# A hybrid attention and linear-recurrence layer: the recurrence's instruction order per direction, merged gate operations, and the layer norm's moments from two accumulating operations

## The edit

- The loops over n are split at n = 20 on PE, ACT and DVE, and each part has an order of its own. The bodies become helper functions.
- On ACT the gate of unit z now comes before the transposed keys of n and the decays of u; before, it came after them. On DVE, from n = 20 on, state (n) and scan (z) come before the keys' and queries' products of u. Before, the order was products of u, masked scores of n, state of n, scan of z.
- The gate chain works in place in `X`; the keys' decay goes to `X`, the queries' decay to `Y1`.
- The running totals of the scan's ends get a column per segment, so the copy of the carry falls away. Values' evacuation uses another order of banks.
- RMS norm and output gate: the half logarithm of the mean square is added to the gate's logarithm on DVE, and one exponential on ACT serves both. Gain and gate are applied in one operation.
- Output projection: both halves go to the two banks of `PV[0]`, and one DVE operation over 1,024 columns adds the residual and sums the row. ACT squares the row with an accumulated sum and makes the variance from both sums. The two statistics, the aggregate and the shift on DVE fall away. The key-value product of n >= 20 goes to `PR[0]`.

The diff, cut to its core. The lines removed from the loops of ACT and DVE are those printed above. The helpers of which only the call is shown (`ofevac`, `qevach`, `square`, `ogate`, `kprod`, `qprod`, `scored`) hold the old operations with the tiles changed as said.

```diff
-    BKV, BY1 = PV[0][:, 0, :], PV[0][:, 1, :]
+    BY = PV[0]
     BT, BA = PV[1][:, 0, :], PV[1][:, 1, :]
     BV, BO = PR[0][:, :], PR[1][:, :]
+    def bkv(n):
+        return PV[0][:, 0, :] if n < 20 else BV
...
             def ssmat(n):
-                x = loc(n) - 16
-                e.wait_ge(S["asq"], x)
+                e.wait_ge(S["asq"], loc(n) - 16)
                 if n + 1 < 40:
                     e.wait_ge(S["vat"], loc(n + 1))
                 e.matmul(BA, lhsT=ONESF[:, :], rhs=RS[:, :], start=True, stop=True).then_inc(S["pSS"], 1)
...
+                if k > 0:
+                    e.wait_ge(S["vr"], k)
...
+            for n in range(-2, 20):
+                z, o = n + 2, n - 1
+                zblk(z)
+                if n >= 0:
+                    tmat(n)
+                    vblk(4 + n)
+                else:
+                    vblk(2 * n + 4)
+                    vblk(2 * n + 5)
+                if o >= 0 and unit(o)[3]:
+                    omat(o)
+                if z < 20 and unit(z)[3]:
+                    qhblk(z)
+                if n >= 0:
+                    kvmat(n)
+            for n in range(20, 45):
                 z, o, k = n + 2, n - 1, n - 29
-                here = 0 <= n < 40
-                if 0 <= o < 40 and unit(o)[3]:
-                    omat(o)
-                if here:
-                    tmat(n)
+                bo = 20 <= o < 40 and unit(o)[3]
                 if z < 40:
                     zblk(z)
-                if here:
+                if o < 40 and unit(o)[3]:
+                    omat(o)
+                if bo:
+                    ghblk(o)
+                if n < 40:
+                    tmat(n)
                     kvmat(n)
-                if z < 20 and unit(z)[3]:
-                    qhblk(z)
-                if n < 0:
-                    vblk(2 * n + 4)
-                    vblk(2 * n + 5)
-                if here and n < 20:
-                    vblk(4 + n)
-                if here and n >= 20 and unit(n)[3]:
-                    ghblk(n)
-                if 20 <= o < 40 and unit(o)[3]:
+                if bo:
                     ssmat(o)
                 if 0 <= k < 16:
-                    yhalf(k, 0)
-                    yhalf(k, 1)
...
+            def fgate(z):
+                d, g, h, local = unit(z)
+                x = X[z % 2][:, 1:513]
+                e.wait_ge(S["pz"], z + 1)
+                if z >= 2:
+                    e.wait_ge(S["vke"], z - 1)
+                e.activation(out=x, in_=BZ, func=AF.Exp, scale=-1.0, bias=dc(D_NZ + 4 * d + h)).then_inc(S["ae"], 1)
+                e.wait_ge(S["ae"], z + 1)
+                e.activation(out=x, in_=x, func=AF.Ln, bias=dc(D_ONE)).then_inc(S["al1"], 1)
+                e.wait_ge(S["al1"], z + 1)
+                e.activation(out=SIG[z % 2][:, :], in_=x, func=AF.Exp, scale=-1.0).then_inc(S["asg"], 1)
+                e.wait_ge(S["asg"], z + 1)
+                e.activation(out=x, in_=SIG[z % 2][:, :], func=AF.Ln, scale=dc(D_OML + 4 * d + h), bias=dc(D_LB + 4 * d + h)).then_inc(S["alf"], 1)
+            def ket(n):
+                e.wait_ge(S["pT"], n + 1)
+                if n >= 2:
+                    e.wait_ge(S["pKV"], n - 1)
+                e.activation(out=KET[n % 2][:, :], in_=BT, func=AF.Identity).then_inc(S["aket"], 1)
+            def decay(u):
+                d, g, h, local = unit(u)
+                e.wait_ge(S["vsu"], u + 1)
+                e.activation(out=X[u % 2][:, 1:513], in_=Y1[u % 2][:, :], func=AF.Exp, scale=-1.0 if d == 0 else 1.0).then_inc(S["akx"], 1)
+                if local:
+                    e.wait_ge(S["akx"], u + 1)
+                    e.activation(out=Y1[u % 2][:, :], in_=Y1[u % 2][:, :], func=AF.Exp, scale=1.0 if d == 0 else -1.0).then_inc(S["aqx"], 1)
+                e.wait_ge(S["vps"], u + 1)
+                if u >= 2:
+                    e.wait_ge(S["vst"], 4 * (u - 1))
+                    if loc(u - 2) > 0:
+                        e.wait_ge(S["gs"], 2 * loc(u - 2))
+                e.activation(out=CM[u % 2][:, :], in_=PSM[u % 2][:, :], func=AF.Exp).then_inc(S["acm"], 1)
...
+            def meansq(o):
+                x = loc(o) - 16
+                e.wait_ge(S["pSS"], x)
+                e.activation(out=RS[:, :], in_=BA, func=AF.Ln, scale=1.0 / 128.0, bias=dc(D_RE)).then_inc(S["alns"], 1)
+            def oscale(o):
+                x = loc(o) - 16
+                e.wait_ge(S["vad"], x)
+                e.activation(out=GE[o % 2][:, :], in_=GE[o % 2][:, :], func=AF.Exp, scale=-1.0).then_inc(S["ags"], 1)
+            def rowsq(k):
+                e.wait_ge(S["vr"], k + 1)
+                e.activation(out=QS[:, 3, 0:2, :].rearrange("p a c -> p (a c)"), in_=LNB[k % 4][:, :], func=AF.Square,
+                             accum_out=MV[k % 2][:, 2:3]).then_inc(S["ass"], 1)
+            def moments(k):
+                v = MV[k % 2]
+                e.wait_ge(S["ass"], k + 1)
+                e.wait_ge(S["vmn"], k + 1)
+                e.activation(out=v[:, 3:4], in_=v[:, 1:2], func=AF.Identity, scale=v[:, 0:1], bias=v[:, 2:3]).then_inc(S["alv"], 1)
+                e.wait_ge(S["alv"], k + 1)
+                e.activation(out=v[:, 4:5], in_=v[:, 3:4], func=AF.Ln, scale=1.0 / DM, bias=dc(D_LE)).then_inc(S["alnv"], 1)
+                e.wait_ge(S["alnv"], k + 1)
+                e.activation(out=v[:, 14:15], in_=v[:, 4:5], func=AF.Exp, scale=-0.5).then_inc(S["arsv"], 1)
+                e.wait_ge(S["arsv"], k + 1)
+                e.activation(out=v[:, 15:16], in_=v[:, 1:2], func=AF.Identity, scale=v[:, 14:15]).then_inc(S["anm"], 1)
+            def rnorm(k):
+                v = MV[k % 2]
+                e.wait_ge(S["anm"], k + 1)
+                e.activation(out=LNB[k % 4][:, :], in_=LNB[k % 4][:, :], func=AF.Identity, scale=v[:, 14:15], bias=v[:, 15:16]).then_inc(S["arn"], 1)
+            for n in range(-2, 20):
+                z, u, o = n + 2, n + 1, n - 1
+                fgate(z)
+                if n >= 0:
+                    ket(n)
+                if u >= 0:
+                    decay(u)
+                if o >= 0 and unit(o)[3]:
+                    ofevac(o)
+                if z < 20 and unit(z)[3]:
+                    qevach(z)
+            for n in range(20, 46):
                 z, u, o, k = n + 2, n + 1, n - 1, n - 30
...
+                bo = 20 <= o < 40 and unit(o)[3]
+                if z < 40:
+                    fgate(z)
+                if n < 40:
+                    ket(n)
+                if u < 40:
+                    decay(u)
+                if o == 19:
+                    ofevac(o)
+                if bo:
+                    square(o)
                 if 0 <= k < 16:
...
+                    rowsq(k)
+                if bo:
+                    ogate(o)
                 if 0 <= k < 16:
-                    e.wait_ge(S["vnm"], k + 1)
-                    e.activation(out=LNB[k % 4][:, :], in_=LNB[k % 4][:, :], func=AF.Identity, scale=MV[k % 2][:, 14:15],
-                                 bias=MV[k % 2][:, 15:16]).then_inc(S["arn"], 1)
+                    moments(k)
+                if bo:
+                    meansq(o)
+                    oscale(o)
+                if 0 <= k < 16:
+                    rnorm(k)
...
+            def kprod(u):
...
+            def osum(o):
+                _, g, h, _ = unit(o)
+                x = loc(o) - 16
+                e.wait_ge(S["pO"], loc(o))
+                if x > 2:
+                    e.wait_ge(S["voh"], x - 2)
+                e.tensor_tensor(out=O32[o % 2][:, :], in0=BO, in1=OF[:, g - 1, h, :], op=ALU.add).then_inc(S["vo"], 1)
+            def addlog(o):
+                x = loc(o) - 16
+                e.wait_ge(S["alns"], x)
+                e.wait_ge(S["agl"], x)
+                e.scalar_tensor_tensor(out=GE[o % 2][:, :], in0=RS[:, :], scalar=0.5, in1=GE[o % 2][:, :],
+                                       op0=ALU.mult, op1=ALU.add).then_inc(S["vad"], 1)
+            def ogated(o):
+                _, g, h, _ = unit(o)
+                x = loc(o) - 16
+                e.wait_ge(S["ags"], x)
+                e.scalar_tensor_tensor(out=GE[o % 2][:, :], in0=BQ, scalar=cc(C_GH + h), in1=GE[o % 2][:, :],
+                                       op0=ALU.add, op1=ALU.mult).then_inc(S["vgt2"], 1)
+                e.wait_ge(S["vgt2"], x)
+                if 4 - g >= 2 and h == 0:
+                    e.wait_ge(S["pY"], 4 * (3 - g))
+                e.scalar_tensor_tensor(out=OH[(4 - g) % 2][:, h, :], in0=O32[o % 2][:, :], scalar=cc(C_GAIN + h), in1=GE[o % 2][:, :],
+                                       op0=ALU.mult, op1=ALU.mult).then_inc(S["voh"], 1)
+            def resid(k):
+                v, b = MV[k % 2], LNB[k % 4]
+                e.wait_ge(S["pY"], k + 1)
+                e.wait_ge(S[f"xn{k % 4}"], 16 * (k // 4 + 1))
+                if k >= 2:
+                    e.wait_ge(S["arn"], k - 1)
```

(129 more changed lines are left out.)

199 lines of the change are left out of this document (26 added, 173 removed).

## What the kernel has to compute

```python
def hgrn2_forget(z, lb_logits, layer):
    ...
    f = lb + (1.0 - lb) * jax.nn.sigmoid(z)
    return jnp.log(f), 1.0 - f

    # hgrn2_chunk_scan, one chunk
    b = jnp.cumsum(gc, axis=2)
    o_inter = jnp.einsum('bhtd,bhde->bhte', qc * jnp.exp(b), S)
    a = jnp.einsum('bhtd,bhtsd,bhsd->bhts', qc, jnp.exp(diff), kc)
    o_intra = jnp.einsum('bhts,bhse->bhte', a, vc)
    S = jnp.exp(b_last[:, :, 0, :, None]) * S + jnp.einsum('bhsd,bhse->bhde', kc * jnp.exp(b_last - b), vc)

    # hybrid_layer, after both mixers
    o_h = (o_fwd + o_bwd).transpose(0, 2, 1, 3)
    o_h = o_h * lax.rsqrt(jnp.mean(jnp.square(o_h), axis=-1, keepdims=True) + RMS_EPS)
    o_h = o_h.reshape(B, T, D_HG) * hg_norm_gain.astype(jnp.float32)
    o_h = o_h.astype(x.dtype) * jax.nn.silu(g_h)
    y = jnp.einsum('bte,ed->btd', jnp.concatenate([o_a, o_h], axis=-1), w_out) + b_out
    r = (DEEPNORM_ALPHA * x + y).astype(jnp.float32)
    mu = jnp.mean(r, axis=-1, keepdims=True)
    var = jnp.mean(jnp.square(r - mu), axis=-1, keepdims=True)
    r = (r - mu) * lax.rsqrt(var + LN_EPS) * ln_gain.astype(jnp.float32) + ln_bias.astype(jnp.float32)
```

## Where the time went without the edit

| quantity | value |
|---|---|
| time, median of 3 runs (lowest, highest) | 665.3 us (665.03, 668.91) |
| profiled execution: its own time, span of its slowest core | 663.77 us, 662.2 us |
| PE, DVE, ACT, POOL busy over the span | 78%, 72%, 64%, 29% |
| PE, DVE, ACT busy in 340 to 375 us (forward, output units) | 30.39, 27.63, 26.63 of 35 us |
| the same in 520 to 560 us (backward, with layer norm) | 35.75, 35.38, 28.79 of 40 us, granted clock 0.86 |
| the same in 640 to 662 us, with POOL | 7.40, 8.41, 5.21, POOL 18.41 of 22 us |
| gate's four ACT operations (L620, L622, L624, L626), mean | 688, 722, 630, 815 ns |
| decays on ACT (L582, L584, L590); transposed keys on ACT (L595) | 621, 630, 189 ns; 581 ns |
| keys' product (L850), queries' product (L856), masked scores (L866) on DVE | 920, 790, 680 ns |
| state on DVE (L819), four per unit; sum of the scan's ends (L784), subtraction (L789), pair sums (L793), carry copy (L798) | 347, 172, 425, 156, 154 ns |
| layer norm on DVE: two residuals (L902, L827), two statistics (L907, L830), aggregate (L832), shift (L878) | 681, 677, 695, 694, 209, 616 ns |
| output norm's ACT operations: square (L607), logarithm (L648), exponential (L650) | 630, 673, 630 ns |
| gate's matmuls of one pass of 8 (L215, into ps) and output projection (L448) | 512 columns each |

### Profiler output for the unedited kernel

One profiled execution on the slowest core, in us unless ns is written; L12 is line 12 of the kernel. 1 busy time (PEld: TensorE's weight loads), 2 busy tenths in 40 slices (PEclk: granted clock), 3 DMA queues, 4 the chain that ended last, 5 costly groups with the idle time before them and its releaser, 6 DMA issues.

```text
span 662.2 us, 11921 instructions; the slowest of 8 cores (656.2 to 662.2 us)
## 1 busy us (share of the span) xinstructions
PE 516.9 (78%) x3488; PEld 242.8 (37%) x3488; DVE 475.9 (72%) x840; ACT 422.7 (64%) x679; POOL 194.3 (29%) x142
## 2 busy tenths in 40 slices
PE   0889699889987667888888875676887879787791
PEld 0334244445444323444444432233333333343230
DVE  1223068998989866777777776687789888888572
ACT  2345387787876345776777765688877677765331
POOL 6000003221222310033222230021105644456577
PEclk9989899999998798999999998688899798798796
DMA  9999939520315840000000009001101122112233
GB/s 134 155 184 183 199 89 184 112 104 9 113 58 120 124 68 1 1 1 1 1 2 1 2 1 187 6 1 64 65 2 63 65 96 97 65 64 97 96 132 123
DMA packets 29663, 50.81 MB, mean 77 GB/s; under 512 B 1440, under 2 KB 23584, under 8 KB 29472
## 3 DMA queue, kind: packets, MB, share of 16 engines
q0 software_dynamic: 19808, 17.83, 19.8%
q1 hardware_dynamic: 9792, 32.22, 14.3%
HBM read 56.86 MB, written 8.39 MB: 99 GB/s over the span
## 4 chain that ended last, share of the span: by engine, by line
ACT 27%; PE 23%; DVE 22%; issue 16%; DMA 5%; POOL 3%; ACTq 1%; DVEq 1%; another core or an unknown queue 1%; POOLq 0%
PE pr L215 11%; DMA xt<-xT 5%; ACT y L622 4%; DVE y L774 4%; PE ps L215 4%; ACT sig L624 3%; ACT x L620 3%; ACT x L626 3%; DVE rb L721 2%; DVE p L713 2%; PE pr L448 2%; ACT x L582 2%; PE pv L289 2%; DVE y L789 2%; ACT px L546 2%
## 5 line engine op out<-in xcount | busy, mean ns | idle before, releaser
L215 PE MATMUL ps<-xt,w 128*128 128x512 bf16 x576 | 149.4, 406 | 0.2 <-ACT x L620 0.2
L215 PE MATMUL pr<-xt,w 128*128 128x512 bf16 x384 | 94.3, 393 | 4.8 <-DMA w<-w_in 4.8
L934 POOL TENSOR_TENSOR rb<-tg,rb 128x512 f32<-128x512 f32 x16 | 30.3, 1895 | 186.5 <-DVE rb L721 186.5
L215 PEld LDWEIGHTS ps<-xt,w 128*128 128x128 bf16 x576 | 54.7, 103 | 62.9 <-issue 15.2
L980 POOL TENSOR_TENSOR s<-yr,cm 128x384 bf16<-128x384 f32 x32 | 26.5, 828 | 166.8 <-DVE yr L819 166.8
L215 PE MATMUL pr<-w,xs 128*128 128x512 bf16 x160 | 39.4, 411 | 21.8 <-DMA w<-w_in 17.2
L995 POOL TENSOR_TENSOR lnb<-lnb,lnp 128x1024 f32<-128x1024 f32 x16 | 41.2, 2577 | 50.7 <-ACT lnb L653 50.7
L721 DVE RECIPROCAL rb<-pv 128x256 f32<-128x256 f32 x32 | 55.8, 1745 | 0.0
L976 POOL TENSOR_SCALAR s<-yc,cm 128x128 bf16<-128x128 f32 x32 | 39.0, 1219 | 54.6 <-ACT cm L590 54.6
L215 PEld LDWEIGHTS pr<-xt,w 128*128 128x128 bf16 x384 | 35.1, 100 | 47.8 <-issue 12.9
L546 ACT ACTIVATE px<-ps 128x928 f32<-128x928 f32 (+1 forms) x48 | 46.5, 970 | 7.9 <-PE ps L265 7.9
(11 more groups left out here) (112 smaller groups left out, 1074.6 us busy)
## 6 DMA issues: line engine op xcount, KB each, us to landing
stg<-tab SPq DMA_DIRECT2D x12, 896.0 KB, 5.1
w<-w_in POOLq DMA_DIRECT2D x8, 1024.0 KB, 14.5
lnb<-xN SPq DMA_DIRECT2D x16, 512.0 KB, 3.4
out<-lnb SPq DMA_DIRECT2D x16, 512.0 KB, 2.6
xt<-xT POOLq DMA_DIRECT2D x4, 1024.0 KB, 30.0
xt<-xT POOLq DMA_DIRECT2D x4, 512.0 KB, 11.7
w<-w_out POOLq DMA_DIRECT2D x2, 1024.0 KB, 15.1
vx<-vx SPq DMA_DIRECT2D x16, 120.0 KB
```

The source lines that it names most:

```text
L215: ins = e.matmul(out, lhsT=lhs(k), rhs=rhs(k), start=(k == 0), stop=(k == 7))
L934: e.tensor_tensor(out=RB[u % 2][:, :], in0=TG[u % 3][:, :], in1=RB[u % 2][:, :], op=ALU.mult).then_inc(S["gpr"], 1)
```

## A guess before measuring

The prediction took a loop of waits through ACT and DVE, not one engine's sum, to bound the recurrence. It summed 665 + 13 + 3 + 12 + 1 = 694 us, shaded to 690 for overlapping waits, range 672 to 706.

## Timing with the edit

Change in run time: +3.4%.

The kernel after takes 690.0 us (median of 4 runs, 684.0 to 690.6) against 665.2 us (median of 4, 663.8 to 668.9): the ratio is 1.034 with a 95% interval of 1.027 to 1.042. It is slower by 25 us. The profiled execution took 690.6 us, its slowest core 689.1 us.

The account below looks back on a forecast made before the run.

Parts of the forecast that it names:

- Backward halo: First backward units: a longer loop up to the keys' product takes 9.4 us instead of 6.45; five units lose 13 us.
- The loop as it was before: Backward halo in the kernel before: gate, scan, decay and keys' product make one unit 6.45 us.
- Backward with output: The next five backward units, without layer norm: each 0.5 us longer by the added logarithm, 3 us more.
- Layer-norm iterations: Backward units with layer norm: a second loop makes 13.33 us into 15 us; nine lose about 1.3 us each, 12 in all.
- Forward direction: Forward units: the loop stays near 7.6 us, no change.
- The tail: End of the kernel: POOL bounds it, and it comes 1 us later for the square.
- The other side: Whole kernel: ACT and PE hide the waits, DVE's savings and a tighter forward loop give 645 us; faster by over 1% 0.14.
- the two backward loops: Loops of waits in the backward halo, 9.4 us a unit, and in the layer-norm iterations, 15 us each.

## Afterwards

### Why the prediction was right in its sum and wrong in several of its terms

The main cause of the slower kernel is the backward part's order. On ACT the gate of the unit two ahead stands in front of the transposed keys, the decays and the square of the present units, and DVE and PE have orders that fit. With the order of the kernel before put back on all three engines for the backward part, and every merged operation kept, the kernel took 663.7 us, against 690.0 after the change and 665.2 before: 26.3 us, as much as the loss of 24.8 and a little more. That run keeps the 10.5 us that the forward order gained, and loses them again mostly where the two orders meet (7 us) and in the tail (4 us). Which of ACT's and PE's orders is needed for the loss was not run; DVE's alone, put back, made the kernel slower (695.2 us).

- **Backward halo (the units that only carry the state), forecast 9.4 us a unit and 13 us in five units.** The forecast loop was gate, transposed keys, key-value product, state, scan, keys' product. The trace shows 9.16 us from one keys' product to the next, through exactly these steps, and 13.4 us for the five. Two points were missed. The hand-over between the forward and the backward order costs 3.6 us of the 13.4 by itself (10.68 us for that unit against 7.09 with the old forward order), while the forecast had spread the loss evenly. And there was a second loop under the first: with DVE's products moved ahead of the state alone, the kernel became slower still (695.2 us), since PE waited for the transposed keys and then still had the next gate's matmuls to do, 8.1 us a unit. The working has a slip too: 9.4 less 6.45, five times, is 14.8 us and not 13.
- **The loop as it was before** was said to be gate, scan, decay and keys' product. The chain of waits of the kernel before goes on after the decays with the transposed keys on ACT, and then the next gate; the keys' product ran beside it. The 6.45 us were read from the trace, so the sum was not hurt.
- **Backward with output, forecast +3 us, measured +5.6.** The forecast counted only an added logarithm on DVE. It is in the chain of waits, but in a longer loop of 10.77 us: ACT's logarithm of the mean square (at 443.06), the added logarithm, the keys' product (444.56), the operation that applies the output gate (445.83), then the next output gate's matmuls, which need the bank that it has just read (446.72), the transposed keys (448.98), the state, and a scan that takes 1.63 us here and 1.23 in the halo. The logarithm alone does not explain the loss: with the backward order put back this stretch took 47.3 us against 54.3, the logarithm still in it, and 48.8 before the change.
- **Layer-norm iterations, forecast 15 us each and +12 us in nine; measured 14.9 us on the mean of eight and +11.3 us.** The forecast loop is in the chain: square, its matmul sum, projection, next gate's matmuls, gate, keys, decays, square. Here too the forecast's own figures give more than it added up: 15 less 13.33, nine times, is 15 us. Moments made by statistics on DVE again left the period alone (117.9 us for eight instead of 119.5, 689.5 us in all), and so did taking POOL's work away from beside DVE (120.8 us). The order put back took 9.2 us off the eight.
- **Forward direction, forecast as unchanged at 7.6 us a unit; measured 7.0 us, 10.5 us less over 16 units.** This term was wrong, and it was put at nothing without a sum. ACT in the kernel before sat idle 1.65 us in a unit waiting for the scan of the gate that it had just made; the new order removes that wait. What ends the wait of the next gate in the new order is PE, busy in 33.25 of 35 us. With the forward order put back alone the 16 units took 122.7 us instead of 112.1 and the kernel 701.0 us, so the gain is the order's.
- **The tail, forecast +1 us with POOL as its bound; measured +9.3 us.** This term was wrong as well. The projection used to fill one bank while DVE read the other. Now one operation reads both, PE waits for it, and a tile takes 5.98 us where POOL needs 4.8. With the last four tiles on two pairs of banks in turn, POOL set the pace again, the stretch behind the last scan took 76.4 us instead of 83.3, and the kernel 684.2 us. The forecast read that POOL was busy at the end and did not ask what would feed it. The rest of the 9.3 us was not isolated; POOL holding back the gated output (2.8 us for 0.75 us of work) lies in the chain of waits there.
- **The other side, 645 us if ACT and PE hid the waits and the forward loop got tighter.** The forward loop did get tighter. The waits were not hidden. DVE lost 24 us of busy time, and none of it came out: even with the old backward order each of the last four layer-norm units took 13.6 us, where the old kernel took 13.3 to 13.8. There the queries' product took 2.84 us beside POOL's layer-norm operations instead of 0.85, so DVE was as busy as before (47.5 of 55 us against 47.8 of 54), and ACT had taken on the row's square and the moments.

So the time of 690 us was met by luck in the sum. A gain of 10 us and a loss of 8 us, neither forecast, cancelled. The forecast's figures for one turn of each loop, multiplied out, would have given 699 us, which its smaller totals brought to 694, and the last 4 us were taken off for waits that might overlap, which no run shows. What the forecast can claim are the two backward loops and their lengths, 25 us forecast and 24.7 measured (13.4 + 11.3), 3.6 of them the hand-over.

### What to carry to other kernels

Where engines issue in order and work on several units at once, write down each loop from an instruction to its own next turn, through every engine's order, and add up the durations. A loop that closes within one iteration is a bound that no merging of operations off it can lower, and moving one engine's part may only reveal the next loop. Price a term from the rows of its own stretch, not from a mean over stages: the forecast put the keys' product at 1.0 us, near its mean of 0.92 from 345 us on, and in the halo it takes 0.69. And before two operations on two PSUM banks become one on both, look at whether the banks were what let the producer run ahead.

### What the runs showed of the hardware

A DVE operation on two SBUF tiles took 2,801 ns (median) where POOL's elementwise operation of 2.34 us started beside it, and 750 ns with that operation cut to 8 columns. A waiting operation is shown as busy, so 19 of the 31 us of that DVE row were waiting (16 x 0.75 = 12 us is the work). The scan took 1.62 instead of 1.22 us in the units where POOL scales the state beside it; no run took that work away. The kernel before had most of POOL's layer-norm operations beside DVE work that reads PSUM or one SBUF tile. It lost on the keys' product (1.36 us on the mean of nine from 480 us on, instead of 0.69) and on the shift of one column (0.62 us on the mean, 0.16 at least; 2.19 us at 635.81, beside POOL's operation of 635.64 to 637.98).

One residual over 1,024 columns from two PSUM banks with a row sum took 1,212 ns and 80 ns for reading the sum, where two over 512 columns had taken 681 and 677 ns. The square with a row sum on ACT took 1,047 ns and 188 ns for its sum.

PE's granted clock fell to a mean of 0.66 at 410 to 445 us of the kernel after, where PE was busy in 20.65 of 35 us. With DVE's products moved ahead, eight matmuls of 512 columns took 3.43 us in the halo, after PE had been idle for 3.90 us and at a mean granted clock of 0.59 (400 to 420 us), against 1.73 to 1.74 us where the clock was 1.00: the two levels, 1.2 and 2.4 GHz. Those matmuls stand in the loop that made PE wait. How much of the kernel's whole loss is the lower clock was not isolated.
